# A hybrid retention and sliding-window attention layer: the loading phase in another order

**Profile.** One profiled execution on the slowest core, in us unless ns is written; L12 is line 12 of the kernel. 1 busy time (PEld: TensorE's weight loads), 2 busy tenths in 40 slices (PEclk: granted clock), 3 DMA queues, 4 the chain that ended last, 5 costly groups with the idle time before them and its releaser, 6 DMA issues.

```text
span 340.0 us, 7064 instructions; the slowest of 8 cores (332.1 to 340.0 us)
## 1 busy us (share of the span) xinstructions
PE 281.6 (83%) x1726; PEld 134.3 (39%) x1726; DVE 200.2 (59%) x589; ACT 170.5 (50%) x329; POOL 185.2 (54%) x202
## 2 busy tenths in 40 slices
PE   0765897595649999999999999999999796978655
PEld 0512445241215445444545453544545332324321
DVE  1632774766338485858577685948585552627341
ACT  3430155536335658575666666665655744343520
POOL 2436574184684757483847557575737546263620
PEclk9999999896969999999999999999999967679987
DMA  6999829578997766677847475765627324040231
GB/s 187 272 333 338 254 91 292 176 133 280 278 240 229 176 144 176 156 199 127 227 116 218 126 201 120 227 96 159 145 61 145 90 87 134 22 151 36 62 94 64
DMA packets 64103, 56.61 MB, mean 167 GB/s; under 512 B 45408, under 2 KB 46528, under 8 KB 64064
## 3 DMA queue, kind: packets, MB, share of 16 engines
q1 hardware_dynamic: 64064, 56.16, 61.6%
HBM read 37.14 MB, written 8.39 MB: 134 GB/s over the span
## 4 chain that ended last, share of the span: by engine, by line
PE 51%; DVE 18%; DMA 10%; issue 10%; ACT 4%; POOL 3%; SPq 2%; DVEq 1%; POOLq 0%; ACTq 0%
PE p_b L413 37%; PE p_b L586 8%; DMA s_st<-w_in 4%; DMA s_st<-w_out 4%; PE p_b L491 2%; DVE s_ys L894 2%; DVE s_bst L883 2%; DVE s_par L865 2%; DVE s_xr L924 2%; DVE s_ssq L826 2%; DMA s_xs<-x 2%; DVE s_qkn L836 2%; DVE s_mixed L917 1%; ACT s_xn L654 1%; PE p_b L518 1%
## 5 line engine op out<-in xcount | busy, mean ns | idle before, releaser
L413 PE MATMUL p_b<-s_w_in_bf,s_xT 128*128 128x512 bf16 (+1 forms) x768 | 183.5, 389 | 18.1 <-DVE s_t L813 6.5
L413 PEld LDWEIGHTS p_b<-s_w_in_bf,s_xT 128*128 128x128 bf16 x768 | 73.8, 103 | 99.8 <-issue 47.1
L586 PE MATMUL p_b<-s_w_out_bf,s_mT 128*128 128x512 bf16 x256 | 60.8, 392 | 3.7 <-DMA s_mT<-s_mixed 3.7
L1092 POOL TENSOR_TENSOR s_mixed<-s_ys,s_gates 128x512 bf16<-128x512 f32 x16 | 20.3, 1267 | 63.3 <-ACT s_gates L721 63.3
L735 ACT ACTIVATE s_Pff<-p_b,s_mtmp 128x512 f32<-128x512 f32 x62 | 40.9, 685 | 26.1 <-POOL s_Pbf L1083 26.0
L1083 POOL TENSOR_TENSOR s_Pbf<-s_Pff,s_EBc 128x512 bf16<-128x512 f32 x32 | 39.9, 1268 | 24.1 <-ACT s_Pff L735 24.1
L586 PEld LDWEIGHTS p_b<-s_w_out_bf,s_mT 128*128 128x128 bf16 x256 | 25.5, 100 | 36.4 <-issue 8.3
L1083 POOL TENSOR_TENSOR s_Pbf<-s_Pff,s_EBp 128x512 bf16<-128x512 f32 x30 | 37.5, 1272 | 0.0
L735 ACT ACT_TABLE_LOAD x15 | 19.2, 1283 | 33.8 <-PE p_b L491 33.8
L851 DVE TENSOR_TENSOR s_sT<-p_b,s_par 128x256 bf16<-128x256 f32 x32 | 12.1, 419 | 40.5 <-PE p_b L518 40.5
L1061 POOL TENSOR_SCALAR s_xn<-s_xs,s_ss 128x1024 bf16<-128x1024 f32 x16 | 18.9, 1182 | 21.4 <-ACT s_ss L662 21.4
(11 more groups left out here) (93 smaller groups left out, 337.2 us busy)
## 6 DMA issues: line engine op xcount, KB each, us to landing
s_xs<-x SPq DMA_DIRECT2D x16, 512.0 KB, 5.2
s_xr<-x SPq DMA_DIRECT2D x16, 512.0 KB, 5.4
out<-s_xr SPq DMA_DIRECT2D x32, 256.0 KB, 2.3
s_st<-w_in SPq DMA_DIRECT2D x14, 512.0 KB, 9.6
s_rt<-rope SPq DMA_DIRECT2D x16, 256.0 KB, 5.3
s_st<-w_out SPq DMA_DIRECT2D x6, 512.0 KB, 12.5
s_xr<-w_in SPq DMA_DIRECT2D x5, 512.0 KB, 15.5
s_xr<-w_out SPq DMA_DIRECT2D x2, 512.0 KB, 11.2
```

What stands on the lines that cost most here:

```text
L413: ins = pe.matmul(out[:, 0:n], xT[t % NXT][:, c, :], w_in_bf[:, c, c0:c0 + n], start=c == 0, stop=c == 7)
L586: ins = pe.matmul(B_O[hf][:, :], mT[t % 2][:, c, :], w_out_bf[:, c, hf * 512:(hf + 1) * 512], start=c == 0, stop=c == 7)
L1092: pool.tensor_tensor(mixed[:, 0:512], ybuf, gate_r, ALU.mult).then_inc(g_mr, 1)
```

**Old kernel.**

| what | value |
|---|---|
| median of 3 runs | 339.82 us (338.38 to 340.01) |
| profiled execution, its own time | 341.53 us |
| span of its slowest core (core 6) | 340.0 us; all cores 332.1 to 340.0 us |
| granted TensorE clock, mean of the cores | 0.913 to 0.937 |
| busy: TensorE matmul, VectorE, ScalarE, GpSimd | 281.6, 200.2, 170.5, 185.2 us |
| chain that ended last: TensorE, VectorE, DMA | 51%, 18%, 10% of the span |
| DMA traffic | 56.61 MB, mean 167 GB/s |
| rotation of one tile, first 85 us | VectorE 0.689 + 0.681 us, GpSimd 0.802 + 0.990 us |
| ScalarE pass over 128x1024 of x, first 85 us | 1.054 us |

**Task.**

```python
# x (8, 2048, 1024) f32; w_in (1024, 2816); w_out (1024, 1024)
h = rms_norm(x, norm_w)
proj = einsum('bsd,de->bse', h, w_in)
rq, rk, rv, rg, sq, sk, sv, sg = split(proj)   # 256, 256, 512, 512, 512, 128, 128, 512
rq, rk = rotary(rq), rotary(rk)                # 4 heads of 64
ro = retention(rq, rk, rv)                     # chunks of 128, decay per head, running state
ro = group_norm(ro) * ret_norm_w * silu(rg)
so = sliding_window_attention(sq, sk, sv, q_norm_w, k_norm_w, sinks, rel_bias)
#    8 query heads, 2 key heads, rms_norm on q and k, window 128, bucket bias, a sink per head
so = so * silu(sg)
x = x + einsum('bse,ed->bsd', concat([ro, so]), w_out)
```

**Patch.** The local q, k, v weights (`C_SQ`, `C_SKV`) are loaded, cast and used first, then retention q, k (`C_QK`) and v (`C_V`). The late pieces get another list of landing buffers. For tiles 0 to 5 ScalarE does the scaling of x as well as the statistics, and tile 5 is transposed by TensorE instead of by DMA. Casts stand in the engines' programs in the order of landing, among the other work; the second half of the output weights is cast in step 1 instead of step 0, and two of its pieces are issued inside step 0. PSUM banks and the waits on them follow the new order.

```diff
@@ -32,18 +32,18 @@
 P_NW, P_RW, P_QW, P_KW, P_SK, P_RB, P_ID, P_MC, P_N = 0, 8, 16, 80, 144, 152, 408, 536, 664
 
 
-W_FRONT = [(0, c0, 512, c, 2) for c0 in (C_QK, C_V, C_SQ) for c in (0, 2, 4, 6)]
-W_FRONT += [(0, C_SKV, 256, c, 4) for c in (0, 4)]
+W_FRONT = [(0, C_SQ, 512, c, 2) for c in (0, 2, 4, 6)] + [(0, C_SKV, 256, c, 4) for c in (0, 4)]
+W_FRONT += [(0, c0, 512, c, 2) for c0 in (C_QK, C_V) for c in (0, 2, 4, 6)]
 W_GATES = [(0, c0, 512, c, 2) for c0 in (C_RG, C_SG) for c in (0, 2, 4, 6)]
 W_OUT = [(1, c0, 512, c, 2) for c0 in (0, 512) for c in (0, 2, 4, 6)]
 PIECES = W_FRONT + W_GATES + W_OUT
 N_FRONT = len(W_FRONT)
-LATE_SLOTS = (0, 1, 2, 3, 5, 6)
+LATE_SLOTS = (4, 5, 6, 0, 1, 2, 3, 4, 5, 6, 0, 1, 2, 3, 0, 1)
 
 
 def piece_slot(n):
 
-    return n % 10 if n < N_FRONT else LATE_SLOTS[(n - N_FRONT) % 6]
+    return n % 10 if n < N_FRONT else LATE_SLOTS[n - N_FRONT]
 
 
 def slot_turn(n):
...
@@ -288,16 +294,19 @@
                     sp.wait_ge(v_rot, t - 3)
                 sp.dma_start(out=rt[t % 4][:, :], in_=rope_d[t * 128:(t + 1) * 128, :]).then_inc(drt[t % 4], 16)
 
+            def load_piece(n):
+                matrix, c0, cols, first, chunks = PIECES[n]
+                before = [m for m in range(n) if piece_slot(m) == piece_slot(n)]
+                if before:
+                    sp.wait_ge(v_cast, casts_done(before[-1]))
+                    sp.wait_ge(g_cast, casts_done(before[-1]))
+                src = (wout_d if matrix else win_d).rearrange("(c p) n -> p c n", p=128)
+                sp.dma_start(out=wslot[piece_slot(n)][:, :].rearrange("p (c n) -> p c n", c=chunks),
+                             in_=src[:, first:first + chunks, c0:c0 + cols]).then_inc(dw[piece_slot(n)], 16)
+
             def load_w(matrix, c0):
                 for n in pieces_of(matrix, c0):
-                    _, _, cols, first, chunks = PIECES[n]
-                    before = [m for m in range(n) if piece_slot(m) == piece_slot(n)]
-                    if before:
-                        sp.wait_ge(v_cast, casts_done(before[-1]))
-                        sp.wait_ge(g_cast, casts_done(before[-1]))
-                    src = (wout_d if matrix else win_d).rearrange("(c p) n -> p c n", p=128)
-                    sp.dma_start(out=wslot[piece_slot(n)][:, :].rearrange("p (c n) -> p c n", c=chunks),
-                                 in_=src[:, first:first + chunks, c0:c0 + cols]).then_inc(dw[piece_slot(n)], 16)
+                    load_piece(n)
 
             def store(t, hf):
                 sp.wait_ge(v_ot, 2 * t + hf + 1)
...
@@ -339,27 +348,31 @@
             sp.dma_start(out=t1[0:96, 0:264], in_=ohb_d).then_inc(d_ohb, 16)
             sp.dma_start(out=par[:, :], in_=par_d).then_inc(d_par, 16)
             load_x(1)
+            sq, out1 = pieces_of(0, C_SQ), pieces_of(1, 512)
+            load_piece(sq[0])
+            load_piece(sq[1])
+            load_x(2)
+            load_piece(sq[2])
+            load_piece(sq[3])
+            load_x(3)
+            load_w(0, C_SKV)
+            load_rot(0)
+            load_rot(1)
             load_w(0, C_QK)
-            load_rot(0)
-            load_x(2)
-            load_rot(1)
-            load_x(3)
-            load_w(0, C_V)
             load_rot(2)
             load_rot(3)
-            load_w(0, C_SQ)
-            load_w(0, C_SKV)
+            load_w(0, C_V)
             load_x(4)
-            load_rot(4)
             load_w(0, C_RG)
             load_x(5)
             load_w(0, C_SG)
-            turn_x(LEAD + 1)
+            load_rot(4)
             load_x(6)
             load_w(1, 0)
             load_xr(0)
             load_rot(5)
-            load_w(1, 512)
+            load_piece(out1[0])
+            load_piece(out1[1])
             for t in range(NT):
                 f = t + LEAD
                 if t > 0:
@@ -379,6 +392,9 @@
                 turn_ret(t)
                 if f < NT:
                     turn_qn(f)
+                if t == 0:
+                    load_piece(out1[2])
+                    load_piece(out1[3])
                 if t > 0:
                     store(t - 1, 1)
             turn_swa(NT - 1)
...
@@ -598,33 +600,42 @@
             pe.wait_ge(v_ident, 1)
             transpose_x(0)
             transpose_x(1)
+            proj_sq(0)
+            proj_sq(1)
+            transpose_x(2)
+            proj_sq(2)
+            transpose_x(3)
+            proj_skv(0)
+            proj_skv(1)
+            proj_skv(2)
+            proj_sq(3)
+            proj_skv(3)
+            transpose_qn(0)
+            transpose_qn(1)
             proj_qk(0)
+            transpose_qn(2)
             proj_qk(1)
-            transpose_x(2)
+            transpose_qn(3)
             proj_qk(2)
-            transpose_x(3)
             proj_qk(3)
-            for f in range(LEAD):
-                proj_v(f)
-                transpose_qk(f)
-            for f in range(LEAD):
-                proj_sq(f)
-            for f in range(LEAD):
-                proj_skv(f)
-            transpose_qn(0)
+            transpose_qk(0)
+            transpose_qk(1)
+            proj_v(0)
+            transpose_qk(2)
+            proj_v(1)
+            transpose_qk(3)
+            proj_v(2)
+            proj_v(3)
             transpose_x(LEAD)
             for t in range(NT):
                 f = t + LEAD
                 if f < NT:
                     proj_qk(f)
-                if t == 0:
-                    transpose_qn(1)
-                    transpose_qn(2)
                 scores_cur(t)
                 if f < NT:
                     proj_v(f)
                 if t == 0:
-                    transpose_qn(3)
+                    transpose_x(LEAD + 1)
                 if t > 0:
                     scores_prev(t)
                 proj_rg(t)
...
@@ -660,6 +671,10 @@
                                scale=1.0 / D_MODEL).then_inc(a_ln, 1)
                 act.wait_ge(a_ln, t + 1)
                 act.activation(ss[t % 2][:, 2:3], ss[t % 2][:, 1:2], AF.Exp, scale=-0.5).then_inc(a_rs, 1)
+
+            def scale_x(t):
+                act.wait_ge(a_rs, t + 1)
+                act.activation(xn[t % 2][:, :], xs[t % NXS][:, :], AF.Copy, scale=ss[t % 2][:, 2:3]).then_inc(a_xn, 1)
 
             def bias_exp(half):
                 act.wait_ge(p_e, half + 1)
@@ -746,30 +761,46 @@
                 act.activation(b[:, 12:16], b[:, 8:12], AF.Exp, scale=-0.5).then_inc(a_gn, 1)
 
             norm_stat(0)
+            scale_x(0)
             norm_stat(1)
+            scale_x(1)
             act.wait_ge(v_mt, 7)
             act.activation(esink[:, :], par[:, P_SK:P_SK + 8], AF.Exp, bias=mtmp[:, 4:5], scale=1.0).then_inc(a_es, 1)
             bias_exp(0)
             bias_exp(1)
             norm_stat(2)
+            scale_x(2)
+            square_q(0)
             norm_stat(3)
-            for f in range(LEAD):
-                copy_v(f)
-                copy_qkT(f)
-            for f in range(LEAD):
-                square_q(f)
-            norm_stat(4)
+            scale_x(3)
+            square_q(1)
+            square_q(2)
             square_k(0)
             copy_sv(0)
-            for f in range(LEAD):
-                qk_norm(f)
-                if f + 1 < LEAD:
-                    square_k(f + 1)
-                    copy_sv(f + 1)
-                if f > 0:
-                    copy_qnT(f - 1)
-            norm_stat(5)
-            copy_qnT(3)
+            square_k(1)
+            copy_sv(1)
+            qk_norm(0)
+            square_k(2)
+            copy_sv(2)
+            qk_norm(1)
+            square_q(3)
+            square_k(3)
+            copy_sv(3)
+            qk_norm(2)
+            copy_qnT(0)
+            qk_norm(3)
+            for f in range(1, LEAD):
+                copy_qnT(f)
+            copy_qkT(0)
+            copy_qkT(1)
+            copy_v(0)
+            copy_qkT(2)
+            copy_v(1)
+            norm_stat(4)
+            scale_x(4)
+            copy_qkT(3)
+            copy_v(2)
+            copy_v(3)
             for t in range(NT):
                 f = t + LEAD
                 exps(t, 0)
@@ -777,6 +808,9 @@
                     copy_v(f)
                 if t > 0:
                     exps(t, 1)
+                if t == 0:
+                    norm_stat(LEAD + 1)
+                    scale_x(LEAD + 1)
                 if f + 2 < NT:
                     norm_stat(f + 2)
                 if f < NT:
...
@@ -964,48 +998,49 @@
             dve.tensor_scalar(mtmp[:, 4:5], mtmp[:, 4:5], -1.0, None, ALU.mult, ALU.bypass).then_inc(v_mt, 1)
             qk, v_, sq, skv = pieces_of(0, C_QK), pieces_of(0, C_V), pieces_of(0, C_SQ), pieces_of(0, C_SKV)
             rg, sg = pieces_of(0, C_RG), pieces_of(0, C_SG)
+            out0, out1 = pieces_of(1, 0), pieces_of(1, 512)
             copy_xT(0)
+            cast(sq[0])
+            copy_xT(1)
+            cast(sq[1])
+            dve.wait_ge(a_e, 2)
+            dve.tensor_tensor(EBc[:, :, :], EBp[:, :, :],
```

(193 more changed lines are left out.)

**Outcome.** About level: a run takes 0.48% more time than it did.

The changed kernel took 341.26 us (median of 20 runs, 339.42 to 343.32) against 339.97 us before (20 runs, 337.25 to 341.72). The ratio is 1.0048, with a 95% interval of 1.0025 to 1.0071: slower by half a per cent, about 1.6 us. The profiled execution's slowest core has a span of 341.4 us (core 5); all eight lie between 335.8 and 341.4 us.

The account below looks back on a forecast made before the run. TensorE was taken to bound the steady loop; landed pieces, casts, free buffers and in-order queues the loading phase. Some 11 us less in steps 0 and 1: 339.8 - 11 = 328.8, taken as 328 us, 8 in 10 between 318 and 338.

Parts of the forecast that it names:

- the gain of 11 us itself: Steps 0 and 1: step 2 to begin at about 99 instead of 109.7 us, some 11 us less.
- The first three gate pieces follow into buffers freed early: Loading phase: the DMA queue issued nothing from 33.7 to 46.6 us, gate weights waiting for buffers; no separate gain given.
- The loop starts at about 62 us: End of the loading phase: main loop expected to start at about 62 us, no earlier than before.
- last local weights: Loading phase, a cost: their casts now stand between the rotations, about 3.2 us per tile over two engines.
- Steps 0 and 1 take some 37 us: First two loop steps: some 37 us instead of 48.6, with a rest of waiting for the last two output pieces.
- Taking the turn of x tile 5 off the DMA path: DMA queue: the turn of x(5) leaves the path, with the 5.81 us load queued behind it.
- The strongest way to slower: Step 1: pieces landing near 105 us stall TensorE longer, about 344 us; slower by over 0.5% got 0.09.
- That the supply of bytes sets the last pieces: Follow-up rival, v casts and x tile 5 moved: step 2 at about 107 us, time 338 us; no chance given.
- That the transposed attention output, stuck in the queue behind the two pieces, was what cost: Follow-up rival, step 1: turn put ahead, step 2 about 5 us earlier, about 337 us; held the less likely.

**Why the prediction was wrong.**

The forecast was 328 us, 11 to 12 us faster; the kernel became 0.5% slower (341.26 us against 339.97). All times of stages below are means of the eight cores.

| kernel | loop | step 1 | step 2 | from step 2 to the end | ratio to before |
|---|---|---|---|---|---|
| before | 60.3 | 80.7 | 106.9 | 229.3 | 1 |
| changed | 65.5 | 85.7 | 112.0 | 226.4 | 1.0048 |
| changed, v casts ahead of the rotations | 60.5 | 80.9 | 107.2 | 226.2 | 0.9944 |
| changed, x tile 5 normalised ahead of the loop | 65.7 | 81.0 | 108.2 | 225.9 | 0.9903 |
| changed, last two output pieces not loaded | 65.2 | 85.4 | 105.4 | 226.6 | 0.9954 |
| changed, last two output pieces issued behind the turn of the attention output | 64.6 | 84.7 | 111.9 | 227.1 | 1.018 |
| changed, v casts and x tile 5 together | 59.9 | 75.1 | 100.7 | 225.7 | 0.9848 |
| changed, v casts, x tile 5, last two pieces not loaded | 60.3 | 75.5 | 96.4 | 226.3 | 0.9628 |

The main cause of the measured outcome, slower instead of equal, is the place of the retention-v casts, between the four rotations in the programs of VectorE and GpSimd. Each rotation needs a projection and a hand-over between the two engines, so landed pieces stayed uncast while GpSimd stood idle for 9.68 us, and the first v projection ended on a cast at 57.0 us. That put the loop 5.2 us later. With these casts alone moved ahead of the rotations the loop starts at 60.5 us, where it started before (60.3), step 2 comes 4.8 us earlier, and the ratio to the kernel before is 0.9944 instead of 1.0048. Even so step 2 starts no earlier than before (107.2 against 106.9); what that run gains on the kernel before lies behind step 2 (226.2 against 229.3 us).

The step of the prediction that failed by most is the gain of 11 us itself: steps 0 and 1 were to shrink to some 37 us, with only a rest of waiting, and took 46.5 us as before. Two new waits in program order took the gain: in step 0 TensorE waits 3.90 us for ScalarE's normalisation of x tile 5, and in step 1 TensorE and VectorE wait for the last two output pieces. With the v casts and x tile 5 both moved and nothing left out, step 2 starts at 100.7 us and the kernel takes 333.01 us against 338.33; with the last two pieces not loaded as well, steps 0 and 1 take 36 us.

Point by point:

- "The first three gate pieces follow into buffers freed early": they did, but this removed no silence of the queue. It lasted 12.8 us against 12.9 before, since the fourth gate piece goes into the buffer of the first v piece and waits for its cast. The Trainium skill, "DMA: Bandwidth & Descriptors", section "Anatomy of one DMA — SWDGE (gpsimd) path", says that DMA engines never wait on semaphores and that the wait is made by the issuing sequencer ahead of the dispatch. The section is written for transfers that GpSimd issues; for SyncE, which issues them here, the trace agrees: its program stood still for 12.7 us on one cast, and everything behind it with it.
- "The loop starts at about 62 us": it started at 65.5. The casts between the rotations were named as a cost (of the "last local weights"; in the code they are those of retention v), with 3.2 us of work per tile, but not priced as a chain: with the projections and hand-overs the rotations came 4.0, 3.1 and 3.0 us apart on VectorE, and GpSimd's last v cast had to wait for all four.
- "Steps 0 and 1 take some 37 us": this was the largest error. They took 46.5 us, as before (46.6); the 48.6 us that the forecast started from is one core's, the slowest, and 2 us above the mean. Of TensorE's waits in step 1, the one for VectorE's scaling of q stayed (3.59 us before, 3.18 after), the one of 6.54 us for a rotation vanished, and two new ones came, one in each step. In step 0 TensorE waited 3.90 us for ScalarE, which normalises x tile 5 only after the scores and a v copy of that step; with this work moved ahead of the loop step 0 falls from 20.2 to 15.3 us. In step 1 TensorE and VectorE waited for the last two output pieces: without their load step 1 falls from 26.3 to 20.0 us, while step 2 grows from 15.8 to 17.0.
- Taking the turn of x tile 5 off the DMA path was counted as pure gain. It made a new dependence, ScalarE to TensorE, in the middle of a step, and TensorE's program is in order as well.
- The strongest way to slower was described rightly: pieces issued inside step 0 only behind GpSimd's late cast of the first output half, and VectorE's state update held behind their casts. If they landed near 105 us, it said, the time would be 344 us. They were issued at 97.5 us and cast at 104.6 and 105.9 us on the slowest core. The mechanism was right and the chance wrong: slower by over 0.5% got 0.09, and no time was worked out for SyncE's chain. On the slowest core GpSimd casts the first output piece at 89.9 us, the load of the residual into that buffer goes out at 90.7, then four DMA transposes, then the two pieces.
- Two rivals fell. That the supply of bytes sets the last pieces: with the v casts and x tile 5 moved, and all bytes loaded, step 2 came 11.3 us earlier, at 100.7 us. That the transposed attention output, stuck in the queue behind the two pieces, was what cost: put ahead of them it arrived in time, and step 2 still began at 111.9 us, because the second half of the output projection and VectorE's state work waited for the casts. So moving it gains nothing by itself; what its place costs once the pieces land earlier was not tried.

The loss ahead of the loop is larger than the measured 1.6 us because 2.9 us came back after step 2. Most of this lies in step 13 (16.1 us before, 13.7 changed), where code and order of work are the same and the granted clock differs: 0.68 between 285 and 300 us before, 0.89 changed, on the slowest cores. Every variant of the changed kernel had 225.7 to 227.1 us from step 2 to the end, whenever its step 2 began. The forecast took this stretch to stay as it was, so without this luck the miss would have been larger. Why the clock came out higher was not tried.

**What to carry to other kernels.**

When a loading phase is reordered, cast a landed piece ahead of the work that waits for another engine, and look for what the engine's program holds back behind that work: its buffer, the next load and the load queue all hang on it. A wait that is removed counts only up to the next wait of the same step; write out the in-order chain of each engine, the DMA issuer too, up to the first step that needs the last piece. A description of how a change can go wrong needs a time worked out from rows before it is given a small chance.

**What the runs showed of the hardware.**

- A DMA transpose queued behind two 512 KB loads of the same queue was seen only after both had landed. Where the two loads were left out, the transpose of the attention output was issued by 97.72 us and TensorE went on with it at 98.99 us; in the changed kernel it was issued by 99.75 us behind the two pieces, VectorE's casts of these began at 104.59 and 105.91 us, and TensorE went on at 106.53 us. The Trainium skill, "DMA: Bandwidth & Descriptors", section "Queues, rings and completion order", says that each DMA engine takes descriptors in the order of its ring; the trace agrees, 1.3 against 6.8 us. No run separates this order from the sharing of the engines' bandwidth.
- TensorE's granted clock on the changed kernel's slowest core was 1.00 up to 39 us, 0.50 from 40 to 46 us and 1.00 again from 47 us; it stayed at the lower level (1.2 GHz) although the records show TensorE busy without a gap from 42 us on. Ahead of the fall it had waited 1.06 and 1.28 us for VectorE with five transposes and four matmuls between, and 0.96 us just behind it. Groups of eight matmuls at the lower level took 3.62 us instead of 1.89. These waits alone do not decide it: on core 3, after waits of 1.06, 1.28 and 1.35 us at the same places, the clock was 1.00 until 50 us. In the kernel before it was 1.00 between 42 and 50 us on all cores; changed it was 0.71 on the slowest and 0.71 to 0.84 on seven of eight. The v casts moved ahead left it low (0.75 on the slowest core), and the loop still started where it did before.
